# A mixture-of-experts decoder layer on one core: the up products' matmuls taken in another order

## The chip, the cores and the metric

The kernel runs on one core of a Trainium2 chip. Its engines work side by side and meet only at semaphores: TensorE (matmuls and transposes, results in PSUM), VectorE, ScalarE, GpSimd (also called POOL) and SyncE (SP), which here issues the weight loads. The metric is the device time of one execution in microseconds; shown is the median of several runs.

## What is computed

One decoder layer over 1024 positions of width 1024 in float32: a modulated norm, two groups of mixer heads, an output projection, a second modulated norm and a mixture of experts. Only the last part bears on the change. Every position picks one of 4 groups and two of its 8 experts; the positions are sorted by expert and padded to blocks, and each block goes through its expert:

```python
def run_block(args):
    xb, e = args
    return (jax.nn.silu(xb @ w1[e]) * (xb @ w3[e])) @ w2[e]
```

`w1[e]` and `w3[e]` are 1024 x 512, `w2[e]` is 512 x 1024. The results are weighted by the gates and added to the rows they came from.

## The kernel before

**Blocks.** The kernel takes blocks of 128 rows: one for each of the 32 experts and some extra ones for experts with more rows, 35 in this run. The experts are a ring over five engines. For block b:

- SP loads the three weight matrices of an expert, each in two halves of 1 MB (`weights`, line 521). It waits until the low part of the same half of the block before was made (line 527), because one raw buffer holds each matrix.
- GpSimd gathers the block's rows from memory (`gather`).
- TensorE transposes the 128 rows (`row_transposes`, eight transposes, line 907).
- ScalarE modulates them into `rows_T` (line 1207) and makes `rows_T_high`, the same values in the reduced format `float32r` (`rows_high`, line 1211, signal `x_hi_made`). VectorE subtracts that from `rows_T` and gets `rows_T_low` (`rows_low`, line 1733, signal `x_lo_made`).
- In the same way ScalarE makes the high part of each weight half (`high`, line 1199) and VectorE its low part (`low`, line 1539, signal `lo_made`).
- TensorE forms the up products (`up`, line 919). A float32 product is taken as three reduced ones: high x high, high x low and low x high. `split_product` (line 910) runs over the 8 slices of the contraction and issues the three for each. That is 24 matmuls for w1 into bank PJ0 and 24 for w3 into PJ1.
- ScalarE takes silu of PJ0 (line 1217), VectorE multiplies it with PJ1 into `hidden` (line 1739), TensorE transposes that (`hidden_transposes`, line 931), and both make its high and low part (lines 1221 and 1751).
- TensorE forms the down product (`down`, 24 matmuls into SC0 and SC1), VectorE scales it (lines 1746 and 1747), ScalarE stores it.

**Order.** The order on each engine is written out by hand. In the steady loop TensorE does, for block b: up(b), row transposes of b+1, down(b-1), hidden transposes of b. VectorE does: hidden(b), w1 low for b+1, rows low for b+1, w3 low for b+1, hidden low of b, the scaled rows of b-1, w2 low of b. ScalarE does: silu(b), rows high for b+1, w3 high for b+1, hidden high of b, w2 high of b, the store of b-1, w1 high for b+2. TensorE's loop, like the others, holds two blocks in its body; blocks 0, 1, 30 and 31 stand outside, and the extra blocks run in a second loop with conditions.

**Lines that matter.** `up` begins with the wait for `x_lo_made` (line 920), so no matmul of the product starts before the rows' low part is there; then it waits for `hid_made` of the block before and, at each half, for both low halves of its weights. `rows_high` may overwrite only after `x_lo_made` of the block before (line 1205). The signal `w_used[0]` behind PJ0's last matmul frees w1's high and low buffers, `w_used[1]` (also `up_mm`) behind PJ1's frees w3's and starts silu.

Of the kernel before, what the change touches and what calls it, by code (L numbers as in the profile page):

```python
# [34 lines left out]
KT = D // P  # L35
# [7 lines left out]
FE = 512  # L43
# [10 lines left out]
def trunk(nc, x, c, w_ada, b_ada, norm1_gain, norm2_gain, w_in, a_v_gain, a_w_s, a_b_s, b_w_alpha,  # L54
# [7 lines left out]
    with ctx:  # L62
        def sb(name, shape, dt=F32):
            return ctx.enter_context(nc.sbuf_tensor(name, shape, dt))

        def sem(name):
            return ctx.enter_context(nc.semaphore(name))
# [127 lines left out]
        w_hi = sb("expert_weights_high", [P, 3, EW], F32R)  # L195
        w_lo = sb("expert_weights_low", [P, 3, EW], F32R)
# [4 lines left out]
        x_hi = sb("rows_T_high", [P, KT, P], F32R)  # L201
        x_lo = sb("rows_T_low", [P, KT, P], F32R)
# [185 lines left out]
        w_used = [sem(n + "_used") for n in names]  # L388
        x_hi_made = sem("x_hi_made")
        x_lo_made = sem("x_lo_made")  # L390
# [263 lines left out]
        def _(pe):  # L654
            mm = nc.tensor.matmul
# [238 lines left out]
            for m in range(2 * NT):  # L894
                pe.wait_ge(slots_made, m + 1)
                last = mm(SC2[:, 0:NBLK], place_hot[:, m, :], block_token[:, m, :], start=(m == 0),
                          stop=(m == 2 * NT - 1))
# [12 lines left out]
            def split_product(acc, l_hi, l_lo, n, cols, k_tiles, width):  # L910

                hi, lo = [w[:, n, :].rearrange("p (k n) -> p k n", n=width) for w in (w_hi, w_lo)]
                for k in range(k_tiles):
                    for m, (lhs, rhs) in enumerate(((l_hi, hi), (l_hi, lo), (l_lo, hi))):
                        last = mm(acc[:, :], lhs[:, k, :], rhs[:, k, cols], start=(k == 0 and m == 0),  # L915
                                  stop=(k == k_tiles - 1 and m == 2))
                return last

            def up(b, first=False):
                pe.wait_ge(x_lo_made, b + 1)  # L920
                if not first:
                    pe.wait_ge(hid_made, b)
                for n, acc in enumerate((PJ0, PJ1)):
                    pe.wait_ge(lo_made[n], 2 * b + 2)
                    split_product(acc, x_hi, x_lo, n, slice(0, FE), KT, FE).then_inc(w_used[n], 1)

            def hidden_transposes(b):
                pe.wait_ge(hid_made, b + 1)
# [14 lines left out]
            pe.wait_ge(idx_made, 1)  # L943
            row_transposes(0, 0, 0, True)
            up(0, True)
            row_transposes(1, 0, 1)
            hidden_transposes(0)

            def block_step(b, r, par, first=False, nxt=True):

                up(b)
                if nxt:
                    row_transposes(b + 1, r + par, 1 - par)
                down(b - 1, first)
                hidden_transposes(b)
# [7 lines left out]
            pe.wait_ge(extra_made, 1)  # L963
            n_extra = pe.value_load(nxi[0:1, 0:1], min_val=0, max_val=MAXEXTRA)
            up(NE - 1)
            with pe.If(n_extra > 0):
                row_transposes(NE, NE // 2, 0)
# [883 lines left out]
```

## Time and profile before

| | |
|---|---|
| median of 3 runs | 1303.35 us (1303.0 to 1306.29) |
| the profiled execution's own time | 1302.46 us |
| its span, first to last instruction | 1300.7 us |
| mean granted TensorE clock | 0.934 |
| TensorE matmuls busy | 1124.1 us, 86% of the span, 5468 instructions |
| TensorE weight loads busy | 937.8 us, 72% |
| VectorE busy | 950.5 us, 73%, 1239 instructions |
| ScalarE busy | 843.5 us, 65%, 1103 instructions |
| GpSimd busy | 204.8 us, 16% |
| DMA | 330.92 MB, mean 254 GB/s |

How to read it: the engines overlap, so the shares do not add up. Matmuls are pipelined and their ends are modelled; a matmul's shown duration reaches past the start of the next one. PE is TensorE, PEld its weight loads, DVE VectorE, ACT ScalarE, SPq and ACTq the queues of these engines that issue DMAs. PJ and SC are PSUM banks. The expert blocks fill the span from about 590 to 1251 us.

### The profile page before, as it was taken

The page shows a single profiled execution, that of the slowest core. Times are in us where ns is not written, and L with a number is a line of the kernel's source. Part 1 is how long each engine was busy: PE and PEld are TensorE (multiplying, and loading weights), DVE is VectorE, ACT ScalarE, POOL GpSimd, SP SyncE. Part 2 cuts the span into 40 slices and gives each one's busy share as a digit, 9 for nine tenths or more (in the row PEclk, how much of TensorE's full clock was granted, in tenths as well). Part 3 has the DMA queues.
Part 4 walks back from the last instruction along what each step waited for, and adds up shares of the span by engine and source line. Part 5 has one row for each costly group of instructions (what it writes and reads, how often), then busy time and mean ns, then how long its engine had stood idle before and what let it go on. Part 6 is the DMA issues. An engine that isn't in the chain of part 4 may idle for free.

```text
span 1300.7 us, 15717 instructions
## 1 busy us (share of the span) xinstructions
PE 1124.1 (86%) x5468; PEld 937.8 (72%) x5468; DVE 950.5 (73%) x1239; ACT 843.5 (65%) x1103; POOL 204.8 (16%) x158
## 2 busy tenths in 40 slices
PE   0599999999898999725999999999999999999920
PEld 0489777778776878724888888888888888888820
DVE  5664465552666566682899999999999999999728
ACT  2522556688931224505888888888888888888616
POOL 1020000000000000001223322333223332231022
PEclk9999989899998899757999999999999999999965
DMA  9672101003173553612899999999999999999667
GB/s 347 202 195 66 66 1 66 1 2 130 65 259 118 206 210 146 246 61 98 315 390 396 396 388 388 385 387 400 392 381 386 385 387 385 375 390 369 252 244 305
DMA packets 77583, 330.92 MB, mean 254 GB/s; under 512 B 13522, under 2 KB 14050, under 8 KB 50660
## 3 DMA queue, kind: packets, MB, share of 16 engines
q1 hardware_dynamic: 59732, 278.41, 56.4%
q0 software_dynamic: 10608, 29.37, 6.8%
q10 hardware_dynamic: 7200, 22.58, 4.3%
q8 instruction: 25, 0.41, 0.1%
q14 instruction: 18, 0.15, 0.0%
HBM read 300.97 MB, written 39.32 MB: 262 GB/s over the span
## 4 chain that ended last, share of the span: by engine, by line
PE 58%; DVE 26%; ACT 8%; issue 4%; DMA 3%; ACTq 0%; POOL 0%; DVEq 0%; POOLq 0%
PE PJ L915 30%; PE PJ L729 15%; DVE expert_weights_low L1539 12%; DVE rows_T_low L1733 3%; PE PJ L707 3%; ACT silu L1217 2%; DVE ada_sums L1349 1%; PE SC L698 1%; DVE mix_gain_rows L1349 1%; PE SC L915 1%; PE OB L819 1%; DMA mixer_work<-in_w_ada 1%; PE SC L753 1%; DVE combine_tiles L1822 1%; ACT L995 1%
## 5 line engine op out<-in xcount | busy, mean ns | idle before, releaser
L1539 DVE TENSOR_TENSOR expert_weights_low<-expert_weights,expert_weights_high 128x2048 fp32r<-128x2048 f32 x210 | 470.9, 2283 | 11.1 <-ACT expert_weights_high L1199 11.1
L1199 ACT ACTIVATE expert_weights_high<-expert_weights 128x2048 fp32r<-128x2048 f32 x210 | 389.8, 1906 | 47.8 <-DVE expert_out L1747 33.9
L915 PE MATMUL PJ<-expert_weights_high,rows_T_high 128*128 128x512 f32 x560 | 223.6, 399 | 15.8 <-DVE rows_T_low L1733 15.6
L915 PE MATMUL PJ<-expert_weights_low,rows_T_high 128*128 128x512 f32 x560 | 220.0, 393 | 0.0
L915 PE MATMUL PJ<-expert_weights_high,rows_T_low 128*128 128x512 f32 x560 | 219.6, 392 | 0.0
L915 PEld LDWEIGHTS PJ<-expert_weights_high,rows_T_high 128*128 128x128 f32 x560 | 106.1, 190 | 43.7 <-issue 12.1
L1207 ACT ACTIVATE rows_T<-T,sh,a 128x128 f32<-128x128 f32 x280 | 101.4, 467 | 39.2 <-PE T L907 39.2
L915 PEld LDWEIGHTS PJ<-expert_weights_high,rows_T_low 128*128 128x128 f32 x560 | 106.1, 190 | 22.5
L915 PEld LDWEIGHTS PJ<-expert_weights_low,rows_T_high 128*128 128x128 f32 x560 | 106.2, 190 | 21.0
L915 PE MATMUL SC<-expert_weights_high,hidden_T_high 128*128 128x512 f32 x280 | 113.2, 404 | 7.0 <-DVE expert_weights_low L1539 7.0
L915 PE MATMUL SC<-expert_weights_high,hidden_T_low 128*128 128x512 f32 x280 | 110.5, 395 | 0.0
L915 PE MATMUL SC<-expert_weights_low,hidden_T_high 128*128 128x512 f32 x280 | 110.3, 394 | 0.0
L618 POOL COPY block_col<-block_tokens 128x1 int32 (+1 forms) x35 | 6.2, 178 | 576.0 <-PE T L907 417.2
L621 POOL DMA_INDIRECT token_rows<-xn_scratch,block_col x35 | 94.6, 2703 | 7.0 <-issue 2.4
L729 PE MATMUL PJ<-even_weights_high,token_cols_high 128*128 128x512 f32 x192 | 81.3, 424 | 3.9 <-DVE even_weights_low L1406 3.9
L729 PE MATMUL PJ<-odd_weights_high,token_cols_high 128*128 128x512 f32 x192 | 80.5, 419 | 0.8 <-ACT mixer_rows L1045 0.8
L729 PE MATMUL PJ<-even_weights_low,token_cols_high 128*128 128x512 f32 x192 | 77.8, 405 | 0.0
L729 PE MATMUL PJ<-odd_weights_low,token_cols_high 128*128 128x512 f32 x192 | 77.5, 404 | 0.0
L729 PE MATMUL PJ<-even_weights_high,token_cols_low 128*128 128x512 f32 x192 | 77.5, 404 | 0.0
L729 PE MATMUL PJ<-odd_weights_high,token_cols_low 128*128 128x512 f32 x192 | 77.3, 403 | 0.0
L620 POOL TENSOR_TENSOR block_col_copy<-block_col 128x1 int32<-128x1 int32 x35 | 70.1, 2004 | 3.0
L915 PEld LDWEIGHTS SC<-expert_weights_high,hidden_T_high 128*128 128x128 f32 x280 | 53.4, 191 | 17.3 <-DVE expert_weights_low L1539 7.2
(299 smaller groups left out, 1896.5 us busy)
## 6 DMA issues: line engine op xcount, KB each, us to landing
expert_weights<-in_w SPq DMA_DIRECT2D x210, 1024.0 KB, 7.5
expert_out_scratch<-expert_out ACTq DMA_DIRECT2D x34, 512.0 KB, 7.9
mixer_work<-in_w_ada SPq DMA_DIRECT2D x8, 2048.0 KB, 9.2
expert_out_scratch<-zeros POOLq DMA_DIRECT2D x4, 2048.0 KB, 15.6
even_weights<-in_w_in SPq DMA_DIRECT2D x6, 1024.0 KB, 7.2
mixer_rows<-in_w_ada SPq DMA_DIRECT2D x2, 2048.0 KB, 18.4
odd_weights<-in_w_in SPq DMA_DIRECT2D x4, 1024.0 KB, 10.7
mixer_rows<-in_x POOLq DMA_DIRECT2D x8, 512.0 KB, 4.3
```

The source lines that it names most:

```text
L620: g.tensor_tensor(idp[:, :], idc[par][:, :], idc[par][:, :], ALU.add)
L621: pool.indirect_dma_start(out=xr[par], out_offset=None, in_=xn2_dram, in_offset=bass.IndirectOffsetOnAxis(ap=idc[par][:, 0:1], axis=0), bo ...
L698: last = mm(ALOW, w_a[:, k, :], hT[i % 2][:, k, :], start=(k == 0), stop=(k == KT - 1))
L707: last = mm(QK[m // 2][:, m % 2, :], lhs, rhs, start=(k == 0 and j == 0), stop=(k == KT - 1 and j == 2))
L729: last = mm(acc[:, :], lhs[:, k, :], rhs, start=(k == 0 and j == 0), stop=(k == KT - 1 and j == 2))
L915: last = mm(acc[:, :], lhs[:, k, :], rhs[:, k, cols], start=(k == 0 and m == 0), stop=(k == k_tiles - 1 and m == 2))
L1199: f(w_hi[:, n, half], raw[:, n, half], ACT.Copy).then_inc(hi_made[n], 1)
L1207: last = f(xT[:, k, :], T4[k // 4][:, k % 4, :], ACT.Identity, scale=a2[:, k:k + 1], bias=sh2[:, k:k + 1])
L1217: f(silu_sb, PJ0[:, :], ACT.Silu).then_inc(silu_made, 1)
L1349: link(stt(acc, w[:, k, :], cT[:, k:k + 1], acc, ALU.mult, ALU.add))
L1539: tt(w_lo[:, n, half], raw[:, n, half], w_hi[:, n, half].bitcast(F32), ALU.subtract).then_inc(lo_made[n], 1)
L1733: tt(x_lo[:, :, :], xT[:, :, :], x_hi[:, :, :].bitcast(F32), ALU.subtract).then_inc(x_lo_made, 1)
```

## The change

`up` no longer calls `split_product`. It waits for the rows' high part instead of the low part, runs the 16 matmuls of a half that read `rows_T_high` (with the weights' high and low part, slice by slice), and then the 8 that read `rows_T_low`. In the first half of a block the wait for `x_lo_made` stands between the two groups. The operands, their number and the accumulation banks are the same; only the order of the sums differs. `down` still uses `split_product`.

```diff
             def up(b, first=False):
-                pe.wait_ge(x_lo_made, b + 1)
+                pe.wait_ge(x_hi_made, b + 1)
                 if not first:
                     pe.wait_ge(hid_made, b)
                 for n, acc in enumerate((PJ0, PJ1)):
+                    hi, lo = [w[:, n, :].rearrange("p (k n) -> p k n", n=FE) for w in (w_hi, w_lo)]
                     pe.wait_ge(lo_made[n], 2 * b + 2)
-                    split_product(acc, x_hi, x_lo, n, slice(0, FE), KT, FE).then_inc(w_used[n], 1)
+                    for k in range(KT):
+                        mm(acc[:, :], x_hi[:, k, :], hi[:, k, :], start=(k == 0), stop=False)
+                        mm(acc[:, :], x_hi[:, k, :], lo[:, k, :], start=False, stop=False)
+                    if n == 0:
+                        pe.wait_ge(x_lo_made, b + 1)
+                    for k in range(KT):
+                        last = mm(acc[:, :], x_lo[:, k, :], hi[:, k, :], start=False, stop=(k == KT - 1))
+                    last.then_inc(w_used[n], 1)
```

## Rows read from the trace of the kernel before

**Rows 1.** The page's part 4: chain that ended last, by line.
```profile
PE PJ L915 30%; PE PJ L729 15%; DVE expert_weights_low L1539 12%; DVE rows_T_low L1733 3%; PE PJ L707 3%; ACT silu L1217 2%; DVE ada_sums L1349 1%; PE SC L698 1%; DVE mix_gain_rows L1349 1%; PE SC L915 1%; PE OB L819 1%; DMA mixer_work<-in_w_ada 1%; PE SC L753 1%; DVE combine_tiles L1822 1%; ACT L995 1%
```

**Rows 2.** Waits, 640 to 1230: who waited for whom, us in total, times, longest.
```profile
PE PJ L915 <- DVE rows_T_low L1733: 6.2, 30, 0.5
```

**Rows 3.** Busy time of stretches: engines busy (instructions), granted clock, DMA share, GB/s.
```profile
640.00:1200.00 560.00, 554.54 (x2588) 461.00 (x2587) 517.19 (x340) 490.95 (x525) 160.00 (x90) 1.00 1.00 387
...
150.00:250.00 100.00, 99.12 (x482) 78.79 (x480) 57.44 (x186) 60.85 (x138) 0.00 (x0) 0.94 0.06 22
```

**Rows 4.** The chain in order of time, one block: start us, us, what.
```profile
903.51 4.48 DVE expert_weights_low L1539 x2
908.00 1.15 DVE rows_T_low L1733
909.15 0.12 issue
```

**Rows 5.** Timeline of TensorE, same block: start, us, operation, [idle before <- releaser].
```profile
902.08 1.05 PE L907 MATMUL T<-ident,token_rows 128*128 128x128 f32 x8
...
902.89 0.48 PE L915 MATMUL SC<-expert_weights_high,hidden_T_high 128*128 128x512 f32 x1
...
908.45 0.63 PE L931 MATMUL SC<-ident,hidden 128*128 128x128 f32 x4
...
909.27 0.49 PE L915 MATMUL PJ<-expert_weights_high,rows_T_high 128*128 128x512 f32 x1 [0.18 <-DVE rows_T_low L1733]
...
914.60 0.39 PE L915 MATMUL PJ<-expert_weights_high,rows_T_low 128*128 128x512 f32 x1
...
914.83 0.39 PE L915 MATMUL PJ<-expert_weights_high,rows_T_high 128*128 128x512 f32 x1
...
920.28 1.05 PE L907 MATMUL T<-ident,token_rows 128*128 128x128 f32 x8
```

**Rows 6.** Timeline of VectorE, same block: w3's low halves, then w2's.
```profile
909.05 4.49 DVE L1539 TENSOR_TENSOR expert_weights_low<-expert_weights,expert_weights_high 128x2048 fp32r<-128x2048 f32 x2
...
915.25 4.48 DVE L1539 TENSOR_TENSOR expert_weights_low<-expert_weights,expert_weights_high 128x2048 fp32r<-128x2048 f32 x2
```

**Rows 7.** Timeline of ScalarE, same block: rows high, w1 high, silu.
```profile
906.10 1.06 ACT L1211 ACTIVATE rows_T_high<-rows_T 128x1024 fp32r<-128x1024 f32 x1
...
915.98 3.73 ACT L1199 ACTIVATE expert_weights_high<-expert_weights 128x2048 fp32r<-128x2048 f32 x2 [1.13 <-DVE expert_out L1747]
920.48 0.60 ACT L1217 ACTIVATE silu<-PJ 128x512 f32<-128x512 f32 x1 [0.77 <-PE PJ L915]
```

**Rows 8.** Timeline around the first two up products.
```profile
596.56 0.79 PE L915 MATMUL PJ<-expert_weights_high,rows_T_high 128*128 128x512 f32 x1 [5.42 <-DVE rows_T_low L1733]
...
613.30 1.06 ACT L1211 ACTIVATE rows_T_high<-rows_T 128x1024 fp32r<-128x1024 f32 x1
...
615.67 0.80 PE L915 MATMUL PJ<-expert_weights_high,rows_T_high 128*128 128x512 f32 x1 [3.79 <-DVE rows_T_low L1733]
...
616.19 4.49 DVE L1539 TENSOR_TENSOR expert_weights_low<-expert_weights,expert_weights_high 128x2048 fp32r<-128x2048 f32 x2 [0.57 <-ACT expert_weights_high L1199]
...
629.06 1.05 PE L907 MATMUL T<-ident,token_rows 128*128 128x128 f32 x8
```

**Rows 9.** Timeline: first matmuls of the last three up products, behind the loop.
```profile
1182.27 0.49 PE L915 MATMUL PJ<-expert_weights_high,rows_T_high 128*128 128x512 f32 x1 [0.28 <-DVE rows_T_low L1733]
...
1200.75 0.49 PE L915 MATMUL PJ<-expert_weights_high,rows_T_high 128*128 128x512 f32 x1 [0.44 <-DVE rows_T_low L1733]
...
1219.26 0.49 PE L915 MATMUL PJ<-expert_weights_high,rows_T_high 128*128 128x512 f32 x1 [0.49 <-DVE rows_T_low L1733]
```

**Rows 10.** Busy time of a stretch, columns as in group 3: ahead of product 1's middle.
```profile
614.00:620.50 6.50, 4.83 (x11) 3.81 (x12) 5.53 (x3) 6.50 (x6) 0.00 (x0) 0.50 0.47 157
```

**Rows 11.** DMA, 900 to 960: GB/s in 40 slices; weight loads of 901 to 960, issue to landing.
```profile
GB/s 371 410 437 431 421 317 393 344 377 355 407 393 371 412 442 418 426 377 404 366 412 358 412 328 377 391 440 421 404 350 437 333 339 350 418 350 399 418 437 429
...
DMA to landing us min/median/max: 5.6/7.4/8.9
```

## The prediction

> **What bounds the kernel now.** I read four views. First the chain that ended last [rows 1]: 30% of the span is TensorE in the up products, and behind them stand VectorE's w low parts (12%) and 3% of VectorE making the rows' low part. The second question is whether that 3% really holds TensorE, so I read the waits of the expert stage [rows 2]: TensorE's first matmul of an up product waited 30 times for the rows' low part, 6.2 us in total. That is small because TensorE is nearly full: 554.5 us busy of 560, at full granted clock [rows 3]. Third, the chain of one block [rows 4]: VectorE makes two w1 low halves (4.48 us), then the rows' low part, and 0.12 us after that TensorE begins. So each block is a ring: up product, silu, hidden, w1 low, rows low, up product. It turns once in 18.20 us (920.28 minus 902.08, row transposes to row transposes) [rows 5]. Fourth, the timelines of each engine show how much of the ring is slack: that is the sum below.
>
> **What the change moves.** The up product still has 48 matmuls and 48 weight loads on the same operands: nothing is added or removed on TensorE. The wait for the rows' low part goes from before the first matmul to behind the sixteenth; in front stands the wait for the rows' high part.
>
> **The gap at the start of an up product.** The four transposes of the hidden rows start at 908.45 and the up product at 909.27, 0.82 us later [rows 5]. Without a wait, eight row transposes start at 902.08 and the next product at 902.89: 0.81 us for a group whose busy time is 1.05, so 0.24 us of the shown busy time lies under the next matmul. Four transposes are shown with 0.63, which leaves 0.39 us. The gap is 0.82 - 0.39 = 0.43 us a block, against 0.18 us of shown idle; so true gap = shown idle + 0.25.
>
> Can the whole gap go? What TensorE then needs at 909.27 - 0.43 = 908.84 is: the rows' high part, made at 906.10 + 1.06 = 907.16 [rows 7]; the w1 low halves, made at 903.51 + 4.48 = 907.99 [rows 4]; the hidden rows, read by the transposes just before. The nearest is 0.85 us early. The moved wait comes 16 matmuls later, at 908.84 + 16 x 0.23 = 912.5, and the low part is done at 909.15: hidden by 3.3 us of TensorE's own matmuls. If that cover were gone (shorter products), the 0.43 us would be back. The second half product needs the w3 low halves, ready at 909.05 + 4.49 = 913.54 [rows 6]; it now starts at 914.83 and would start at 914.40: 0.86 us to spare. The passed wait itself costs nothing by the nearest row: the first and second half product are 0.23 us apart (914.60 to 914.83) across a satisfied wait [rows 5], the same pace as inside a product; the other bound is the 0.1 us by which a first matmul runs longer after a halt, 3 us over all blocks. I take zero.
>
> What is late next, with 17.77 us a block? TensorE itself: it would have no gap left. ScalarE's w1 high halves end at 915.98 + 3.73 = 919.71 and silu starts at 920.48 [rows 7]; silu then comes at 920.05, 0.34 us after. VectorE ends w2's low halves at 915.25 + 4.48 = 919.73 [rows 6], and the down product, which follows the transposes (0.81 us behind 920.28 - 0.43), wants them at 920.66. Behind the moved wait only the rest of the same product is queued on TensorE; no DMA is issued by that engine, and none on SP or POOL is moved. But SP's weight loads are released by VectorE's low parts, so they follow the faster ring.
>
> Thirty blocks have this gap (up products 2 to 31): 30 x 0.43 = 12.9 us. Three more, behind the loop, wait 0.28, 0.44 and 0.49 us [rows 9]; with 0.25 each that is 1.96 us. ScalarE's slack ahead of silu is of that size there too, so I count them whole: 14.9 us.
>
> **The first two up products.** Product 1 starts at 615.67 with the rows' high part ready at 613.30 + 1.06 = 614.36; with some 0.05 us of signal 1.25 us can go. Product 0, at 596.56, waits for the same pair of operations, so another 1.25 us; both are on the path, because transposes, rows and product follow each other [rows 8]. Both products run their first matmuls at half clock: the granted clock is 0.50 from 614.0 to 620.5 [rows 10]. If it comes back at the same moment as before, an earlier start gives only half clock matmuls, and 1.25 us of start are worth about 0.65; two products earlier give about 1.0 us at product 1 (its start moves by 1.25 + 0.65 = 1.9). If it comes back earlier or does not fall, product 1 is held only by its w3 low halves, ready at 616.19 + 4.49 = 620.68 minus what product 0 gained: its second half (24 x 0.2266 = 5.44) could end at 625.6, where it ended at 629.06: 3.5 us. TensorE's idle time before product 1 shrinks from 3.79 to 2.5 us. I take the middle, 2.2 us.
>
> **Sum.** 14.9 + 2.2 = 17.1 us. Against the profiled execution, 1302.46 - 17.1 = 1285.4 us. The median of the three runs is 0.9 us above that execution, so the forecast for a median is 1286.2 us. A measurement of this kernel can tell 0.3%, some 4 us, from no change.
>
> **Unknown: the loop's branch.** TensorE's loop holds two blocks, and its branch lies exactly in this gap. The trace never shows it with no wait behind it. It is no more than the gap less the 0.12 us of signal, 0.31 us every second block: 15 x 0.31 = 4.6 us lost at most. Below nothing is excluded, as a branch gives nothing back. The nearest rows, satisfied waits between the half products and between transposes and down product [rows 5], say zero; I take zero and keep 4.6 us for the range.
>
> By the Trainium skill (Advanced Engine Details and Errata, Control Flow Timing) a compare-and-branch takes about 108 ns; by that alone 15 of them, all exposed, would be 1.6 us.
>
> **Rival: the transfers bind.** DMA engines are shown 1.00 busy at 387 GB/s through the stage [rows 3], that is 387 x 18.2 = 7.04 MB a block. If that is their limit, blocks stay at 18.2 us, the loop's waits only change their name to a DMA, and just the start and the end gain: 2.2 + 2.0, so 1302.46 - 4.2 = 1298.3, or 1299 as a median. Against it: short slices reach 442 GB/s, which would carry 7.04 MB in 15.9 us; and w1's first half is issued at 903.51 + 2.28 = 905.8 and wanted at 915.98, 10.2 us later, where the slowest landing took 8.9 [rows 11]. No engine waits for a weight load in the stage. Loading 7.04 MB in 17.77 us asks for 396 GB/s. Chance 0.08.
>
> The Trainium skill (DMA: Bandwidth & Descriptors, Where 436 GB/s comes from) says that for transfers between HBM and SBUF the HBM side of about 358 GB/s binds. By it a block could not take under 7.04 / 0.358 = 19.7 us and no reordering on TensorE would help. This trace disagrees: 387 GB/s over 560 us [rows 3].
>
> **Rival: the branch is exposed** and eats what it can: 1302.46 - 17.1 + 4.6 = 1290.0, median 1290.9. Chance 0.12. Blocks would then differ, one 17.8 and one 18.1.
>
> **Rival on the other side: the granted clock falls.** With no gap left TensorE might be granted less. Between 150 and 250 us it is 99% busy at a mean granted clock of 0.94 [rows 3]. At 0.94 the 17.77 us of work in a block take 18.90, which is 0.70 longer than now: 33 x 0.70 = 23 us, less 2.2 at the start, so 1323. It decides from a mean clock under 17.77 / 18.20 = 0.976. Against it: the expert stage is just as busy (99%) at 1.00 for 560 us, and product 1 fell to half clock behind an idle 3.8 us, not behind work. Chance 0.05.
>
> **Rival: another wait takes its place** (w1's low halves or ScalarE's high halves come later than the rows say): then only part of 0.43 goes, and half of it would give 1302.46 - 9 = 1293. Chance 0.05.
>
> **How the numbers follow.** The forecast has 0.70, branch 0.12, transfers 0.08, another wait 0.05, clock 0.05. Range: down to the 3.5 us start (1284.9, and 1 us for the spread of runs), up past the exposed branch with the small start (1302.46 - 17.1 + 4.6 + 1.2 + 0.9 = 1292.1) to half of the gap, 1294: 1284 to 1294. Outside lie the transfers and the clock, 0.13, and tails. Faster by over 0.3% (below 1299.4): 0.70 + 0.12 + 0.05 and a part of the transfers' case, 0.88; within it 0.07; slower 0.05.
>
> **What would show it.** Blocks 17.77 us apart; no idle time on TensorE ahead of the up product; the 16 high-times-high and high-times-low matmuls first, the rows' low part done 3 us before its wait; ScalarE ahead of silu idle 0.34 instead of 0.77, products 0 and 1 1.25 us nearer to their rows' transposes. Wrong would be: blocks at 18.2 with ScalarE waiting for a weight load; blocks in pairs of unlike length; a granted clock below 1.00 between 640 and 1200; a new wait for w1's low halves.

## The result, and the profile after

The changed kernel takes 1283.78 us (median of 4 runs, 1282.34 to 1289.49) where the kernel before takes 1303.17 in the same comparison: a ratio of 0.985, 95% interval 0.9827 to 0.9873. Forecast were 1286.2 us and a range of 1284.0 to 1294.0, so the direction was right, the median came out 2.4 us lower than forecast, and it lies 0.2 us below the range. Its profiled execution took 1282.34 us, with a span of 1280.6: 20.1 us less than before, where the sum had said 17.1.

The page of the kernel after: header, TensorE's row of busy times, the chain that ended last, and the groups of the up product, which now stand on three lines (busy time, mean of one, idle time before them and its releaser).

```profile
span 1280.6 us, 15717 instructions
...
PE 1113.2 (87%) x5468; PEld 933.1 (73%) x5468; DVE 950.6 (74%) x1239; ACT 843.2 (66%) x1103; POOL 202.1 (16%) x158
...
PE 73%; DVE 13%; ACT 7%; DMA 4%; issue 3%; ACTq 0%; POOL 0%; DVEq 0%; POOLq 0%
...
L927 PE MATMUL PJ<-expert_weights_high,rows_T_high 128*128 128x512 f32 x560 | 223.8, 400 | 6.7 <-ACT rows_T_high L1219 6.7
L928 PE MATMUL PJ<-expert_weights_low,rows_T_high 128*128 128x512 f32 x560 | 220.6, 394 | 0.0
...
L932 PE MATMUL PJ<-expert_weights_high,rows_T_low 128*128 128x512 f32 x560 | 138.6, 390 | 0.0
```

In the steady loop the chain no longer goes through VectorE's low parts: TensorE is 73% of the whole chain, where it was 58%. The low x high group stands with 138.6 us for 560 matmuls where its neighbours have 220: the mean of one is the same 390 ns, so they are not faster; where eight of one group follow each other their overlaps are counted once. All idle time left ahead of an up product is 6.7 us, in front of the first two, and its releaser is now ScalarE's high part of the rows.

Busy time in a stretch of the expert stage (TensorE matmuls, weight loads, VectorE, ScalarE, GpSimd, granted clock, DMA share, GB/s), against [rows 3]:

```profile
640.00:1180.00 540.00, 540.00 (x2556) 452.95 (x2555) 510.55 (x334) 485.20 (x522) 157.63 (x90) 1.00 1.00 397
```

TensorE has no idle time at all, at full granted clock, and the transfers carry 397 GB/s instead of 387. The timeline of one block, TensorE with the operations that feed it; it answers to [rows 5] and [rows 4]:

```profile
911.84 1.06 ACT L1219 ACTIVATE rows_T_high<-rows_T 128x1024 fp32r<-128x1024 f32 x1
...
913.66 1.22 DVE L1741 TENSOR_TENSOR rows_T_low<-rows_T,rows_T_high 128x1024 fp32r<-128x1024 f32 x1
...
914.19 0.63 PE L939 MATMUL SC<-ident,hidden 128*128 128x128 f32 x4
...
914.58 0.48 PE L927 MATMUL PJ<-expert_weights_high,rows_T_high 128*128 128x512 f32 x1
...
914.90 0.39 PE L928 MATMUL PJ<-expert_weights_low,rows_T_high 128*128 128x512 f32 x1
...
918.33 1.98 PE L932 MATMUL PJ<-expert_weights_high,rows_T_low 128*128 128x512 f32 x8
...
932.35 0.48 PE L927 MATMUL PJ<-expert_weights_high,rows_T_high 128*128 128x512 f32 x1
```

From the hidden rows' transposes to the up product it is 0.39 us, where it was 0.82. The rows' low part ends at 914.88, after the product has begun and 3.4 us before the first matmul that reads it. The next product starts 17.77 us later. Every one of the 32 distances from product 2 to product 34 is 17.76 or 17.77 us, even and odd alike.

ScalarE and VectorE, silu and the product with it, against [rows 7]:

```profile
921.72 3.73 ACT L1207 ACTIVATE expert_weights_high<-expert_weights 128x2048 fp32r<-128x2048 f32 x2 [1.11 <-DVE expert_out L1755]
925.79 0.60 ACT L1225 ACTIVATE silu<-PJ 128x512 f32<-128x512 f32 x1 [0.34 <-PE PJ L932]
...
926.41 0.69 DVE L1747 TENSOR_TENSOR hidden<-silu,PJ 128x512 f32<-128x512 f32 x1 [0.94 <-ACT silu L1225]
```

ScalarE's slack ahead of silu fell from 0.77 to 0.34 us.

The start, against [rows 8], and the busy time around product 1 in both kernels (granted clock third from the end):

```profile
592.49 0.80 PE L927 MATMUL PJ<-expert_weights_high,rows_T_high 128*128 128x512 f32 x1 [4.16 <-ACT rows_T_high L1219]
...
610.91 0.75 PE L927 MATMUL PJ<-expert_weights_high,rows_T_high 128*128 128x512 f32 x1 [2.54 <-ACT rows_T_high L1219]
...
613.00:621.00 8.00, 8.00 (x33) 6.49 (x33) 8.00 (x5) 8.00 (x6) 0.00 (x0) 0.91 0.65 223
```
```profile
613.00:621.00 8.00, 5.33 (x13) 4.23 (x14) 6.03 (x4) 7.97 (x7) 0.00 (x0) 0.57 0.56 189
```

Each of the two waits lost 1.25 us (5.42 to 4.16, 3.79 to 2.54), and full clock was back earlier around product 1. But product 0 itself begins 4.07 us earlier, at 592.49 instead of 596.56. The moved wait explains 1.25 of that. Where the other 2.8 us come from is the open question of the result.

So the profiled spans are split like this, in us:

| | before | after | less |
|---|---|---|---|
| up to product 0 | 596.56 | 592.49 | 4.07 |
| product 0 to product 2 | 39.69 | 37.82 | 1.87 |
| product 2 to product 34 | 583.01 | 568.54 | 14.47 |
| product 34 to the end | 81.44 | 81.75 | -0.31 |

### The profile page after: what moved, and what is told of

Same layout as the page of the kernel before. It is cut to its first block, busy times and chain, and to the rows that moved or that the text cites. A ratio compares the mean times of both kernels' runs of the same rounds, so it can differ in the third digit from the quotient of the medians.

```text
span 1280.6 us, 15717 instructions
## 1 busy us (share of the span) xinstructions
PE 1113.2 (87%) x5468; PEld 933.1 (73%) x5468; DVE 950.6 (74%) x1239; ACT 843.2 (66%) x1103; POOL 202.1 (16%) x158
## 4 chain that ended last, share of the span: by engine, by line
PE 73%; DVE 13%; ACT 7%; DMA 4%; issue 3%; ACTq 0%; POOL 0%; DVEq 0%; POOLq 0%
PE SC L915 15%; PE PJ L729 13%; PE PJ L927 10%; PE PJ L928 10%; PE PJ L932 10%; PE PJ L707 3%; PE T L907 3%; DMA mixer_work<-in_w_ada 2%; DVE mix_gain_rows L1357 1%; DVE ada_sums L1357 1%; PE SC L939 1%; PE SC L698 1%; PE OB L819 1%; PE SC L753 1%; DVE gate_rows L1357 1%
## 5 line engine op out<-in xcount | busy, mean ns | idle before, releaser
L928 PE MATMUL PJ<-expert_weights_low,rows_T_high 128*128 128x512 f32 x560 | 220.6, 394 | 0.0
L932 PE MATMUL PJ<-expert_weights_high,rows_T_low 128*128 128x512 f32 x560 | 138.6, 390 | 0.0
```

The source lines that it names most:

```text
L928: mm(acc[:, :], x_hi[:, k, :], lo[:, k, :], start=False, stop=False)
L932: last = mm(acc[:, :], x_lo[:, k, :], hi[:, k, :], start=False, stop=(k == KT - 1))
```

## The experiments

The question was what belongs to the moved wait, what to the new order of the matmuls and what to neither; and then what bounds the kernel now. "Changed kernel" is the one after.

**The changed kernel again (after_again), and the kernel before again (before_again).** No edit.

> The changed kernel once more, to see how much of the 20.1 us between the two profiled spans belongs to the change. The trace of the changed kernel has its up products 17.77 us apart and reaches up product 0 at 592.49 instead of 596.56: 4.07 us earlier, of which only 1.25 us can be the moved wait. Theory A (moved wait): the remaining 2.8 us come from the stages before the experts, where the two executions were granted the half clock for different stretches, so they differ from run to run: the expert stage, product 0 to the row transposes after product 34, takes the same time again within 0.5 us, while the start of product 0 lies anywhere between 592 and 598. Median 1283 to 1286. Theory B (the change somehow speeds the stages before it too): product 0 starts at 592.5 again, and the median is 1282.5 to 1284.

> The kernel before once more, on the chip of these runs, for the stages ahead of the experts. In its first profile product 0 began at 596.56; taking 1.25 us of moved wait away, the six other profiles of changed kernels reach the same point between 593.7 and 599.4 us, with half clock in different stretches between 140 and 450 us. Theory A (those stages vary by chance, in every kernel): product 0 begins anywhere between 594 and 600, the expert stage from product 0 to product 34 takes 622.7 us within 0.3 as in the first profile. Rival (the change reaches the stages ahead of it): product 0 begins at 596.5 within 0.3 again.

Measured: the changed kernel 1287.15 us on another chip against 1304.99, ratio 0.9876 (0.9846 to 0.9907); the kernel before again 1302.34 against 1302.84, ratio 0.9992 (0.9972 to 1.0013). In the traces, product 0 to product 34 took 606.32 us (606.36 in the first profile of the changed kernel) and 622.51 (622.70 in the first of the kernel before). But product 0 began at 594.49 in the changed kernel, 2 us later than in its first profile, and at 594.55 in the kernel before, 2 us earlier than in its first. Each pair is one and the same code. Busy time between 140 and 220 us, in the mixer, columns as above: kernel before and kernel before again, then the changed kernel and it again.

```profile
140.00:220.00 80.00, 79.94 (x390) 63.35 (x389) 48.42 (x154) 41.35 (x104) 0.00 (x0) 0.96 0.10 35
```
```profile
140.00:220.00 80.00, 79.88 (x401) 62.93 (x400) 48.96 (x155) 44.88 (x109) 0.00 (x0) 1.00 0.08 27
```
```profile
140.00:220.00 80.00, 79.88 (x401) 62.86 (x400) 48.94 (x156) 43.92 (x108) 0.00 (x0) 1.00 0.09 33
```
```profile
140.00:220.00 80.00, 79.97 (x384) 63.61 (x383) 47.33 (x151) 40.30 (x103) 0.00 (x0) 0.94 0.09 33
```

The stretch had a granted clock of 0.96 and 1.00 in two executions of the kernel before, 1.00 and 0.94 in two of the changed one. TensorE is 99.9% busy there each time; at the lower clock it gets fewer matmuls done (390 or 384 instead of 401). That moves this stage: the kernel before is 1.4 us ahead of its first profile at 140 us and 3.8 us at 220 us, counted at the same matmul. But further on it loses part of the lead again, and up to 590 us the mean granted clock is 0.92 in all four profiles. So the clock of this one stretch does not by itself account for the 2 us at product 0; what does stays open. What is shown is that the stages ahead of the experts take some microseconds more or less in each execution, whatever the kernel: with the old wait at product 0 it began at 594.55, 594.93 and 594.95 us in three further profiles (before_again, order_only, loop_only), with the moved one at 592.49, 594.49 and 593.92 in the three of the changed kernel. Theory A held for the stages, though the changed kernel's median, 1287.15 us, lies 1.2 above the 1283 to 1286 that it gave. It also means that two single profiles of this kernel can't be subtracted as wholes: the expert stage can (0.04 and 0.19 us apart, and 606.07 in a third profile of the changed kernel), the way to it can't.

**The order alone.** The wait for the rows' low part goes back in front of the first matmul, the new order stays.

```diff
-                pe.wait_ge(x_hi_made, b + 1)
+                pe.wait_ge(x_lo_made, b + 1)
...
-                    if n == 0:
-                        pe.wait_ge(x_lo_made, b + 1)
```

> The new order of the matmuls with the wait for the rows' low part left in front of the first of them, as before. Theory A (the wait is all of it): as the kernel before, 1303 us within 1.5 us, blocks 18.20 us apart, TensorE idle 0.18 us ahead of each product on the rows' low part. Rival (grouping the matmuls by stationary operand makes TensorE itself faster): matmuls closer than 0.2266 us and blocks under 18.20, below 1300 us.

Measured: 1306.67 us, ratio to the kernel before 1.0009 (0.9987 to 1.003). That is outside the 1303 within 1.5 us, but the kernel before took 1304.99 on this chip, and the interval holds no difference. Product 0 to 34 took 622.65 us, against 622.70. The waits of the whole execution, first in the kernel before, then here:

```profile
PE PJ L915 <- DVE rows_T_low L1733: 15.6, 33, 5.4
```
```profile
PE PJ L927 <- DVE rows_T_low L1739: 15.6, 33, 5.4
```

Regrouping the matmuls is worth nothing by itself. The wait is all of it; the order only makes room for moving it.

**The wait alone, by two matmuls.** The old order, with the wait ahead of the third matmul.

```diff
                     for k in range(KT):
                         mm(acc[:, :], x_hi[:, k, :], hi[:, k, :], start=(k == 0), stop=False)
                         mm(acc[:, :], x_hi[:, k, :], lo[:, k, :], start=False, stop=False)
-                    if n == 0:
-                        pe.wait_ge(x_lo_made, b + 1)
-                    for k in range(KT):
+                        if n == 0 and k == 0:
+                            pe.wait_ge(x_lo_made, b + 1)
                         last = mm(acc[:, :], x_lo[:, k, :], hi[:, k, :], start=False, stop=(k == KT - 1))
```

> The old order (high x high, high x low, low x high for each slice), but the wait for the rows' low part stands ahead of the third matmul instead of the first; in front the wait for the rows' high part. Theory A (0.43 us of cover is enough in the loop): a product could start at 908.84 on the clock of the kernel before, its third matmul comes 0.45 us later at 909.29, and the low part is signalled at 909.27. So blocks 17.77 us apart as with all sixteen matmuls in front, and only products 0 and 1, where 1.25 us are wanted, lose some 0.4 us each: within 1.5 us of the changed kernel's expert stage (606.3 us from product 0 to product 34). Rival (a wait inside a run of matmuls costs, or sixteen are needed): blocks 17.9 to 18.2 us apart.

Measured: 1288.22 us, ratio 0.9862 (0.9832 to 0.9892). Blocks are 17.78 us apart in the loop, so 0.45 us of cover are enough there, as the sum had it (17.85 and 17.88 for the last two). Product 0 to 34 took 608.78 us, 2.4 more than the changed kernel and not within the 1.5 expected. Of these, 1.7 lie between products 1 and 2 and 0.6 behind product 2. The timeline of product 1 (matmuls at half clock are 0.43 us apart, at full clock 0.23):

```profile
615.56 0.63 PE L928 MATMUL PJ<-expert_weights_low,rows_T_high 128*128 128x512 f32 x1
616.23 0.80 PE L931 MATMUL PJ<-expert_weights_high,rows_T_low 128*128 128x512 f32 x1
...
621.09 0.62 PE L928 MATMUL PJ<-expert_weights_low,rows_T_high 128*128 128x512 f32 x1
...
622.02 0.39 PE L928 MATMUL PJ<-expert_weights_low,rows_T_high 128*128 128x512 f32 x1
```

The third matmul waited, 0.67 us behind the second instead of 0.43, and full clock came back 6.6 us after the product's start at 614.97; in the changed kernel, which ran on without the halt, it came back about 3.5 us after the start at 610.91. The other profiles with all matmuls in place fall into two groups. In the seven where both first products start on the high part with sixteen matmuls ahead of the wait, full clock was back 3.3 to 3.8 us after product 1's first matmul; in the four where both keep the old wait, 4.8 to 5.0 us, and there it had already fallen to half 1.8 to 2.0 us before that matmul, while TensorE stood idle. Whether the halt is the cause of the 6.6 us here, one run can't tell. At product 1, then, sixteen matmuls of cover came with 1.7 us that two did not.

**The two parts apart.** In one kernel products 0 and 1 keep the old order and wait and all others are changed (loop_only), in the other the reverse (start_only).

```diff
-            up(0, True)
+            up_old(0, True)
...
             def block_step(b, r, par, first=False, nxt=True):
-                up(b)
+                (up_old if first else up)(b)
```

> Products 0 and 1 in the old order with the old wait, all others changed. Theory A: the loop and the three blocks behind it keep their 14.5 us, the first two products lose what they gained (3.1 us by the two traces: 1.25 at the start of product 0, 0.69 to product 1, 1.18 to product 2). So 3 us slower than the changed kernel, about 1287 us, up products 17.77 us apart from product 2 on. Rival (an early start of the ring is what keeps TensorE full later): the later blocks lengthen too, 1290 us or more.

> The complement: only products 0 and 1 changed, all others as before. Theory A: 3 us faster than before, about 1300 us, up products 18.20 us apart. Rival (the clock at product 1 is chance): its gain is only 1.9 us or less, 1301 us, and the granted clock around product 1 is at half as long as in the kernel before (6.8 us).

Measured: loop_only 1289.06 us, ratio 0.9885 (0.9857 to 0.9912); start_only 1302.21, ratio 0.9991 (0.9969 to 1.0013). In the traces, product 0 to 34 took 607.56 and 621.15 us, and the wait ahead of product 0 was 5.42 and 4.16 us. So loop_only gives 622.70 - 607.56 = 15.1 us, start_only gives 622.70 - 621.15 + 1.25 = 2.8. Together 17.9, where the whole change gives 16.3 + 1.25 = 17.6: the parts add up. The time of start_only as a whole shows no difference that could be measured; its 2.8 us are seen only in the trace. The rival of chance at product 1 had full clock come back as late as before; it came back 3.3 us after the product's start, not 5.0. Loop_only was 1.9 us above the changed kernel's 1287.15 on the same chip, where 3 were expected, and the blocks behind it did not lengthen: 568.53 us from product 2 to 34, as in the changed kernel. In start_only product 1 was followed by product 2 after 19.75 us, against 20.58 before and 19.40 in the changed kernel.

**What bounds it now: less TensorE work.** Seven of the eight low x high matmuls of the w3 product are left out, so that part of the computation is missing.

```diff
-                    for k in range(KT):
+                    for k in (range(KT) if n == 0 else (KT - 1,)):
                         last = mm(acc[:, :], x_lo[:, k, :], hi[:, k, :], start=False, stop=(k == KT - 1))
```

> The changed kernel with seven of the eight low x high matmuls of the w3 product left out (that part of the computation is missing), 7 x 0.2266 = 1.59 us less of TensorE in a block. Theory A (TensorE sets the pace, and ScalarE with VectorE comes 0.3 us behind it): a block shortens from 17.77 to about 17.46 us and no further, 10 us less in all, with silu now waiting for nothing and TensorE idle for 1.3 us a block. Rival (TensorE is far from the next bound): 16.2 us a block, 51 us less. Second rival (transfers bind at 397 GB/s): 17.77 us and waits for weight loads.

Measured: 1271.37 us, ratio to the kernel before 0.9722 (0.9688 to 0.9757). From product 2 to 34 it took 554.41 us, 17.33 a block, not the 16.2 that TensorE alone would need. The waits between 640 and 1150 us:

```profile
DVE hidden L1747 <- ACT silu L1225: 14.8, 30, 1.2
PEld SC L915 <- DVE expert_weights_low L1547: 14.2, 14, 1.1
PE SC L915 <- issue: 14.1, 16, 0.9
PE SC L915 <- DVE expert_weights_low L1547: 11.5, 14, 0.9
```

TensorE now waits at the down product: all its idle time (25.6 us, 30 waits) stands there, and each wait ends 0.05 or 0.10 us behind VectorE's last w2 low half, also where the view says "issue". That wait does not set the pace, though. VectorE is busy 97% of the stage and idle only ahead of `hidden`, for silu, and silu follows ScalarE's w1 high halves without a gap, which follow VectorE's scaled rows:

```profile
917.78 3.72 ACT L1207 ACTIVATE expert_weights_high<-expert_weights 128x2048 fp32r<-128x2048 f32 x2 [1.52 <-DVE expert_out L1755]
...
921.41 0.57 ACT L1225 ACTIVATE silu<-PJ 128x512 f32<-128x512 f32 x1
```

This ring of VectorE and ScalarE turns once in 17.30 us in the loop. So the next bound lies 0.47 us under the present one there, 0.44 as a mean to product 34 (0.31 was expected, and 10 us less in all; it was 14.1 from product 2 to 34). The transfers are not it: the stage ran at 408 GB/s, and no engine is shown waiting for a weight load.

```profile
640.00:1150.00 510.00, 484.33 (x2272) 402.64 (x2271) 495.18 (x324) 463.53 (x504) 54.76 (x90) 1.00 1.01 408
```

**What bounds it now: more VectorE work.** The rows' low part is made twice, the first time into `mix_gains`, which nobody reads there (a tile of its own did not fit: it wanted 2048 B of SBUF, and 704 were left).

```diff
                 dve.wait_ge(x_hi_made, b + 1)
+                tt(mix_gains[:, :].rearrange("p (k t) -> p k t", k=KT), xT[:, :, :], x_hi[:, :, :].bitcast(F32), ALU.subtract)
                 tt(x_lo[:, :, :], xT[:, :, :], x_hi[:, :, :].bitcast(F32), ALU.subtract).then_inc(x_lo_made, 1)
```

> The changed kernel with VectorE making the rows' low part twice in each block (the first time into a tile that nobody reads there), 1.15 us more of VectorE ahead of everything that follows there. Theory A (ScalarE's w1 high halves, which follow VectorE's scaled rows, are 0.34 us from being late): those halves end 1.15 us later, silu waits for them, and a block takes 17.43 + 0.03 + 1.15 = 18.6 us: 0.83 us more for each of some 32 blocks, 27 us slower than the changed kernel, about 1312. Rival (the rows' low part is hidden by 3.3 us of matmuls, so 1.15 us more of it cost nothing): 17.77 us and 1285. Second rival (only VectorE's own busy time counts, 16.8 + 1.1): 17.9 us, 1290.

Measured: 1310.46 us, ratio to the kernel before 1.0062 (1.0037 to 1.0086), 7.6 us above it where the changed kernel is 18 to 20 below. In the traces it takes 24.3 us more than the changed kernel from product 0 to the end (27 expected). Blocks are 18.44 us apart in the loop and 19.0 at the end (18.6 expected). ScalarE's timeline, and TensorE's wait between 640 and 1150 us:

```profile
917.43 3.72 ACT L1207 ACTIVATE expert_weights_high<-expert_weights 128x2048 fp32r<-128x2048 f32 x2 [2.46 <-DVE expert_out L1756]
921.06 0.58 ACT L1225 ACTIVATE silu<-PJ 128x512 f32<-128x512 f32 x1
```
```profile
PE PJ L927 <- DVE expert_weights_low L1547: 9.9, 27, 0.4
```

Silu follows w1's high halves without a gap. The rows' low part has 3.4 us of cover on TensorE, but everything behind it on VectorE has not: ScalarE's next weights follow VectorE's scaled rows. So `hidden` and w1's low halves come late, and TensorE waits for those. The two experiments fit together: the ring of VectorE and ScalarE alone takes 17.30 us (the run with fewer matmuls), the added operation starts 1.13 us ahead of the one it doubles, and 17.30 + 1.13 = 18.43, against 18.44 measured. The expected 18.6 had put the ring at 17.46. Slack is a property of each waiting operation, and VectorE has 0.47 us before the ring is late again.

**A better version: the same idea in the down product.** It starts on w2's high halves and waits for the low ones ahead of its last four matmuls.

```diff
                 pe.wait_ge(hidT_ev, b + 1)
-                pe.wait_ge(lo_made[2], 2 * b + 2)
+                pe.wait_ge(hi_made[2], 2 * b + 2)
...
+                    if hf == 0:
+                        pe.wait_ge(lo_made[2], 2 * b + 2)
+                    for k in range(FKT):
+                        last = mm(acc[:, :], h_hi[:, k, :], lo[:, k, cols], start=False, stop=(k == FKT - 1))
```

> The changed kernel with the same idea in the down product: it waits for w2's high halves, takes the eight matmuls of a half product that read them, and waits for w2's low halves only ahead of the last four. Theory A (in the loop TensorE is full and nothing waits there, at the end one wait of 7.0 us for w2's low halves stands ahead of the last down product): blocks stay 17.77 us apart, and the last down product starts 2.7 us earlier, when the high halves are made; 2.7 us less, the span from product 34 to the last down product's first matmul 21.4 instead of 24.1 us. Rival (VectorE's low halves end the chain anyway): the last four matmuls of the first half wait, under 1 us less.

Measured: 1285.77 us, ratio 0.9843 (0.9816 to 0.987). The last down product did start 21.36 us behind product 34 instead of 24.35, and its result was read 3 us earlier, but from product 34 to the end it took 82.4 us, against 81.75. The saved time came back one step later, between the last store and the gathers that it releases. First the changed kernel, then this one, GpSimd's and ScalarE's issues:

```profile
1233.06 0.34 ACTq L1298 DMA_DIRECT2D expert_out_scratch<-rows_T  x1
...
1237.91 0.96 POOL L648 DMA_INDIRECT combine_tiles<-expert_out_scratch,slot_i  x1 [76.52 <-ACTq L1305]
```
```profile
1233.60 0.34 ACTq L1306 DMA_DIRECT2D expert_out_scratch<-rows_T  x1
...
1241.81 0.96 POOL L648 DMA_INDIRECT combine_tiles<-expert_out_scratch,slot_i  x1 [76.77 <-ACTq L1313]
```

The store took 8.2 us to release them instead of 4.9. It is issued 7.0 us behind the 4 MB load of the residual rows (1226.60), not 9.8 as in the changed kernel (1223.24), so it may share the DMA engines with it. The other profiles say the same: in all twelve with this load in one piece the store was issued 7.0 to 10.0 us behind it, and the gathers started 14.7 to 15.5 us behind the load, whenever the store was issued.

**That load in two halves,** the second behind the last store, in the kernel just shown.

```diff
-            sp.dma_start(fx, x1_dram.rearrange("(i p) n -> p i n", p=P)).then_inc(fx_in, 16)
+            x1_rows = x1_dram.rearrange("(i p) n -> p i n", p=P)
+            sp.dma_start(fx[:, 0:NT // 2, :], x1_rows[:, 0:NT // 2, :]).then_inc(fx_in, 16)
+            sp.wait_ge(y_last_out, 16)
+            sp.dma_start(fx[:, NT // 2:NT, :], x1_rows[:, NT // 2:NT, :]).then_inc(fx_rest_in, 16)
...
+                if i == NT // 2:
+                    dve.wait_ge(fx_rest_in, 16)
```

> In the run with w2's low halves last in the down product the last down product ended 3 us earlier against product 34, but the last store of rows, now issued 7 us behind the start of the 4 MB load of the residual rows instead of 10, took 8.2 us to release the gathers instead of 4.9, and nothing was left of the gain. Here that kernel loads the first four tiles of the residual rows at the same point and the other four once the last store has landed. Theory A (the store shares the DMA engines with that load): the store releases the gathers in about 4.9 us again, and from product 34 to the end it takes 78.6 us instead of 81.75: 3 us less than the changed kernel. Rival (the gathers and the final adds, which want all 12 MB in this stretch, are held by the transfers as a whole): the gathers or the fifth tile's add come later by what was saved, 81.5 us, no gain.

> The changed kernel beside it on the same chip: product 0 to product 34 in 606.3 us, from product 34 to the end 81.75 us, both within 0.5; start of product 0 anywhere between 592 and 597.

Measured on one chip: split_rows_load 1284.64 us, ratio to the kernel before 0.985 (0.9822 to 0.9879); the changed kernel 1283.38, ratio 0.9833 (0.9806 to 0.9861). The store released the gathers after 2.9 us:

```profile
1232.44 0.34 ACTq L1310 DMA_DIRECT2D expert_out_scratch<-rows_T  x1
...
1235.38 0.96 POOL L652 DMA_INDIRECT combine_tiles<-expert_out_scratch,slot_i  x1 [71.41 <-ACTq L1317]
```

So the load had held the store. But the first gathered rows then took longer (ScalarE read them 10.2 us after the first gather was issued, 6.5 in the changed kernel), as the rival had it in part, and from product 34 to the end it took 80.1 us: 2.0 less than after_third's 82.1, not the 3 expected. The times show none of it: the median, 1284.64 us, is 1.3 above the changed kernel's on the same chip. No version that beats the changed kernel measurably was found.

## Why the prediction was right or wrong

- **The gap and its removal: right.** Forecast were 14.9 us for the 33 gaps, of which one lies between products 1 and 2. Measured are 14.47 us from product 2 to 34, and with that gap's 0.43 the same 14.9. Blocks of 17.77 us, the 0.39 us behind the transposes and the 0.34 us ahead of silu came as worked out.
- **The loop's branch: right, and settled.** Even and odd distances are alike, so the branch is hidden; the 4.6 us kept for it were not needed.
- **The moved wait's cover, and zero for a passed wait: right.** The low part ends 3.4 us ahead of its reader, and in the changed kernel, where TensorE passes these waits, blocks take no more than the 17.77 us worked out. One reading behind it was wrong: the 0.1 us by which a first matmul is shown longer was put down to a halt, but it is shown with 0.48 us in the changed kernel too, where there is none.
- **The start: somewhat small.** The term was 2.2 us between 1.0 and 3.5; without the gap at product 2 it measured 1.25 + 1.87 - 0.43 = 2.7 (2.4 against the second profile of the kernel before). The halves of it are those named: 1.25 us at product 0, and at product 1 an earlier start together with an earlier return of the clock.
- **The sum: right within half a microsecond by the traces.** 17.1 us forecast; 16.34 + 1.25 = 17.6 measured. The medians differ by 19.4, 17.8 and 20.3 us in the three comparisons of the two kernels; whether the part above 17.6 is scatter the runs do not separate, and no profile ties it to the change.
- **The step that failed: the lower end of the range.** The prediction went down to 1284.9 us for the largest start and added "1 us for the spread of runs". This 1 us is the term that was too small. The kernel before had shown three times, 3 us wide; its executions on one chip later ran from 1297.26 to 1311.17 us (23 of them), and the changed kernel's medians in the three comparisons were 1283.78, 1287.15 and 1283.38. One of the three lies inside the range, so it was in part chance on which side the result fell. Besides, everything was set against one profiled execution. The stages ahead of the experts, which the change doesn't touch, reached product 0 at 596.56 in that execution. Allowing 1.25 us for the changed kernels, the other profiles of full kernels reached the same point between 593.7 (the first of the changed kernel) and 597.7 (wait_third). The 2.8 us between the first two profiles are more than the whole margin, and they are also the difference between 17.6 and 20.1 (less 0.3 us behind product 34).
- **Rivals.** Transfers as the bound: wrong, 397 and then 408 GB/s were carried. The rule of the Trainium skill (DMA: Bandwidth & Descriptors, Where 436 GB/s comes from) that HBM transfers bind at about 358 GB/s did not hold here. A falling clock: wrong, 1.00 with TensorE 100% busy for 540 us. Another wait in its place: not in the loop; the next ring, VectorE with ScalarE, is 0.47 us away.

## What to carry to other kernels

When an engine waits for the last of several operands, start with the products that don't need it and put the wait where it is read; the order costs nothing, and in the steady loop 0.45 us of cover was nearly as good as 3.6 (17.78 us a block against 17.77). Size such a gain from start to start, as the shown idle time (0.18 us) was less than half of the true gap (0.43). Give the range the scatter of the stages that the change doesn't touch, which takes more than one execution to see, and compare stages, not spans.

## What the runs showed of the hardware that was not expected

- The same stage of the same kernel, with TensorE 99.9% busy, had a granted clock between 0.94 and 1.00 in different executions. Product 0 moved by 2 us as well, but the mean clock of the 590 us ahead of it was 0.92 each time.
- A 512 KB store released its readers 8.2 us after its issue when it was issued 7.0 us behind a 4 MB load, after 4.9 us when 9.8 us behind it, and after 2.9 us when 6.9 us behind a load of 2 MB.
- The busy time of a group counts overlaps of its own matmuls once (1.98 us for eight in a row), so it depends on the order: 138.6 us and 220.6 us for equally many, equally long matmuls. That is the profile's way of counting, not the engine's.
